# One extra home of 1 MB for an early weight row, and another order and grain of loads and products in the last two expert blocks

### What does this kernel compute?

```python
def expert_block(args):
    xb, e = args
    hup = xb @ w_up[e] + b_up[e]                    # w_up[e]: 1024 x 2048, 8 MB
    glu = jnp.minimum(hup[:, 0::2], SWIGLU_LIMIT)
    lin = jnp.clip(hup[:, 1::2], -SWIGLU_LIMIT, SWIGLU_LIMIT)
    act = glu * jax.nn.sigmoid(SWIGLU_ALPHA * glu) * (lin + 1.0)
    return act @ w_down[e] + b_down[e]              # w_down[e]: 1024 x 1024, 4 MB
...
out = jnp.zeros_like(xf).at[row_tok].add(ys * row_w[:, None].astype(ys.dtype))
```

### Which lines change?

The first row of each partition in up tile 0 of expert 1 (1 MB in all) gets a home of its own, in four rooms of 256 KB that are free at that time; it is loaded in four pieces during the output projection and the router, ahead of the first block. The second row goes where the first went before, and expert 2's second row of tile 0 goes where that of expert 1 went; expert 2's first row of tile 0 follows by itself once block 1 has used its tile 0. Blocks 1 and 2 on TensorE and the loads of blocks 2 and 3 on SyncE leave their loops. The block before the last uses its up tiles in the order 2, 3, 0, 1 as the last one does. In the last block the last up tile and the last down tile are loaded in two halves that TensorE waits for separately; the last up tile is used row by row, the selection is turned after the second up tile, and the two halves of the previous block's scatter go behind the up products and behind the turned activations. The output of a block and its turned activations change rooms, and the last block has rooms of its own for its turned activations and its turned selection. VectorE makes the row selection of block 0 a little later, in another room.

```diff
             return tile.rearrange("p (r n j) -> p n r j", r=4, n=2)[:, n]
+        ahead_row = [at(152, 512), at(154, 512), at(144, 512), at(158, 512)]
         bup = at(156, 512)
-        bsel = at(158, SLOTS)
+        bsel = at(149.25, SLOTS)
         bdn = at(194, 512)
         xg = at(192, KT, SLOTS)
         glu_t = at(136, 4 * P)
...
         act_s = lin_t
         sig_t = at(140, 4 * P)
         actT = at(142, 4, 2, SLOTS)
-        y_s = at(144, 4 * P)
+        actT_last = at(144, 4, 2, SLOTS)
+        y_s = at(142, 4 * P)
         selw = at(146, TT, P)
         swT = at(147, TT, P)
+        swT_last = at(148, TT, P)
         selg = at(197.5, TT, SLOTS)
         R1 = at(192, TT * E)
...
                     load_up_tile(0, 0, 0, k)
                 for j in downs_after.get(i, ()):
                     load_dn(0, 0, 0, j)
+            def load_row(dst, e, r):
+
+                return sp.dma_start(dst, w_up[e, 0:2 * P, :].rearrange("(p r) (h n) -> r p h n", r=2, h=2)[r])
+
+            def load_ahead_part(q):
+
+                sp.dma_start(ahead_row[q], w_up[1, 0:2 * P, 512 * q:512 * q + 512]
+                             .rearrange("(p r) n -> r p n", r=2)[0]).then_inc(s["ahead_in"], 16)
+
             sp.wait_ge(s["mixed"], 4)
+            load_ahead_part(3)
             load_up_tile(1, 1, 1, SHARED + 1)
             load_dn(1, 1, 1, 0)
             sp.wait_ge(s["out_ps"], 3)
...
             load_dn(1, 1, 1, 1)
             sp.wait_ge(s["out_ps"], 5)
             load_up_tile(1, 1, 1, SHARED)
+            load_ahead_part(2)
+            sp.wait_ge(s["lg_ps"], 2)
+            for q in range(2):
+                load_ahead_part(q)
             def load_up(b, e, parity, order=ORDER):
...
-            for r in range(2):
-                if r == 0:
-                    sp.wait_ge(s["row_used"], 1)
-                else:
-                    sp.wait_ge(s["up_used"], 1)
-                sp.dma_start(up_w[1][0][:, r], w_up[1, 0:2 * P, :].rearrange("(p r) (h n) -> r p h n", r=2, h=2)[r])\
-                    .then_inc(up_in[1][0], 16)
+            sp.wait_ge(s["row_used"], 1)
+            load_row(up_w[1][0][:, 0], 1, 1).then_inc(s["ahead_in"], 16)
+            sp.wait_ge(s["up_used"], 1)
+            load_row(up_w[0][0][:, 1], 2, 1).then_inc(up_in[0][0], 16)
             for nth, j in enumerate(ORDER_0[1:]):
                 sp.wait_ge(s["up_used"], nth + 2)
                 if j < SHARED:
...
                 else:
                     load_up_tile(2, 2, 0, j)
             load_downs(2, 2, 0)
+            sp.wait_ge(s["up_used"], UT + ORDER.index(0) + 1)
+            load_row(up_w[0][0][:, 0], 2, 0).then_inc(up_in[0][0], 16)
+            sp.wait_ge(s["up_used"], UT + ORDER.index(1) + 1)
+            load_up_tile(2, 2, 0, 1)
+            load_ahead(3, 3, 1)
+            load_downs(3, 3, 1)
+            load_up(3, 3, 1)
+            load_ahead(4, 4, 0)
+            load_downs(4, 4, 0)
             sp.wait_ge(s["table_in"], 16)
...
-            with sp.Fori(2, TURN, 2) as b:
+            with sp.Fori(4, TURN, 2) as b:
...
             last = expert_of(last_b)
-            load_up(last_b, last, 1)
-            load_downs(last_b, last, 1)
+            sp.wait_ge(s["up_used"], UT * last_b - UT + ORDER_LAST.index(0) + 1)
+            load_up_tile(last_b, last, 1, 0)
+            sp.wait_ge(s["up_used"], UT * last_b - UT + ORDER_LAST.index(1) + 1)
+            for r, arrived in enumerate((s["up_tail"], up_in[1][1])):
+                sp.dma_start(up_w[1][1][:, r], w_up[bass.ds(last, 1), 2 * P:4 * P, :]
+                             .rearrange("o (p r) (h n) -> r p (o h) n", r=2, h=2)[r]).then_inc(arrived, 16)
+            sp.wait_ge(s["dn_used"], DT * last_b - 2 * DT + 1)
+            load_dn(last_b, last, 1, 0)
+            sp.wait_ge(s["dn_used"], DT * last_b - 2 * DT + 2)
+            for half, arrived in enumerate((s["dn_tail"], dn_in[1][1])):
+                sp.dma_start(dn_w[1][1][:, 2 * half:2 * half + 2], w_dn[bass.ds(last, 1), 4 * P:8 * P, :]
+                             .rearrange("o (p q r) n -> q p (o r) n", q=2, r=2)[half]).then_inc(arrived, 16)
...
                 transposes([(B[2][:, P * j:P * j + P], xrow[:, P * j:P * j + P]) for j in range(4)])\
                     .then_inc(s["xg_ps"], 1)
-            def scatter(last=False):
-                for t in range(TT):
+            def scatter(tokens=range(TT), turned=swT, last=False):
+                for t in tokens:
                     for n in range(2):
                         r = slice(64 * n, 64 * n + 64)
-                        product = pe.matmul(B[4 + 2 * t + n][:, :], swT[r, t, :], y_s[r, :], start=False,
+                        product = pe.matmul(B[4 + 2 * t + n][:, :], turned[r, t, :], y_s[r, :], start=False,
                                             stop=last, skip_group_check=True)
                         if last:
                             product.then_inc(s["summed"], 1)
+
+            def turn_selection(b):
+
+                pe.wait_ge(s["dsel"], b + 1)
+                transposes([(B[3][:, P * t:P * t + P], selw[:, t, :]) for t in range(TT)])\
+                    .then_inc(s["swt_ps"], 1)
...
-            def expert_block(b, parity, first=False, last_block=False):
+            def expert_block(b, parity, first=False, ahead=False, next_to_last=False, last_block=False):
                 pe.wait_ge(s["xg"], 1 if first else b + 2)
-                order = ORDER_0 if first else ORDER_LAST if last_block else ORDER
+                order = ORDER_0 if first else ORDER_LAST if last_block or next_to_last else ORDER
                 for j in order:
                     if first and j == 1:
                         pe.wait_ge(s["xg"], 2)
-                    if j < SHARED:
-                        pe.wait_ge(up_in[parity][j], 16 * b + (32 if j == 0 and not first else 16))
+                    if last_block and j == order[-1]:
+                        pass
+                    elif j < SHARED:
+                        if ahead and j == 0:
+                            pe.wait_ge(s["ahead_in"], 80)
...
                     by_row = [(r, n) for r in range(2) for n in range(2)]
                     by_bank = [(r, n) for n in range(2) for r in range(2)]
+                    rows = [[up_w[parity][j][:, r, q // 2, 512 * (q % 2):512 * (q % 2) + 512] for q in range(4)]
+                            for r in range(2)]
+                    if ahead and j == 0:
+                        rows = [ahead_row, rows[0]]
+                    if last_block and j == order[-1]:
+                        by_bank = by_row
+                        pe.wait_ge(s["up_tail"], 16)
                     for r, n in (by_bank if j == order[-1] else by_row):
+                        if last_block and j == order[-1] and (r, n) == (1, 0):
+                            pe.wait_ge(up_in[parity][j], 16 * b + 16)
                         for h in range(2):
                             last = pe.matmul(B[n][64 * h:64 * h + 64, :], xg[:, 2 * j + r, :],
-                                             up_w[parity][j][:, r, h, 512 * n:512 * n + 512],
+                                             rows[r][2 * h + n],
                                              start=False, stop=(j == order[-1] and r == 1),
                                              skip_group_check=True)
                         if first and j == 0 and (r, n) == by_row[1]:
                             last.then_inc(s["row_used"], 1)
-                        if j == order[-1] and (r, n) == by_bank[1]:
+                        if j == order[-1] and (r, n) == (1, 0):
                             last.then_inc(s["up_half"], 1)
                     last.then_inc(s["up_used"], 1)
+                    if last_block and j == order[1]:
+                        pe.wait_ge(s["ysb"], b)
+                        turn_selection(b)
                     if first and j == ORDER_0[1]:
                         turn_weights()
                 if first:
                     pe.wait_ge(s["gT"], 1)
+                elif last_block:
+                    scatter(tokens=(0,))
                 else:
                     pe.wait_ge(s["ysb"], b)
                     scatter()
-                pe.wait_ge(s["dsel"], b + 1)
-                transposes([(B[3][:, P * t:P * t + P], selw[:, t, :]) for t in range(TT)])\
-                    .then_inc(s["swt_ps"], 1)
                 if not last_block:
+                    turn_selection(b)
                     gather(b + 2)
...
                 transposes([(B[3][:, P * j:P * j + P], act_s[:, P * j:P * j + P]) for j in range(4)])\
                     .then_inc(s["aT2_ps"], 1)
+                if last_block:
+                    scatter(tokens=(1,))
                 if not last_block:
                     pe.wait_ge(s["glu_sb"], 2 * b + 2)
                     up_bias(b + 1)
                     turn_rows(b + 2)
                 pe.wait_ge(s["aT2"], b + 1)
                 for k in range(KT):
```

(37 more changed lines are left out.)

### What does the profiler show before the change?

How to read it: one execution, slowest core, us unless ns; L and a number is a source line. 1 busy time by engine, 2 the same in 40 slices (tenths; PEclk the granted TensorE clock), 3 DMA queues, 4 the chain that set the end, 5 groups by cost and what they waited for, 6 DMA issues and landing times.

```text
span 1150.5 us, 14360 instructions
## 1 busy us (share of the span) xinstructions
PE 1098.7 (95%) x5292; PEld 447.4 (39%) x5292; DVE 298.5 (26%) x803; ACT 166.2 (14%) x343; POOL 34.1 (3%) x51
## 2 busy tenths in 40 slices
PE   8999999999999999999999999999999999999997
PEld 4468877633333333333333333333333333333332
DVE  5987244151211111111111111111111111111111
ACT  3042440121111111111111111111111111111110
POOL 5120010000000000000000000000000000000000
PEclk9999999999999999999999999999999999999999
DMA  7743587989999999999999999999999999999995
GB/s 216 193 139 73 147 272 275 420 324 408 429 428 428 428 428 428 428 428 428 428 429 428 428 428 428 430 428 429 428 428 428 428 428 428 428 428 428 428 429 234
DMA packets 62710, 435.07 MB, mean 378 GB/s; under 512 B 19760, under 2 KB 28000, under 8 KB 37984
## 3 DMA queue, kind: packets, MB, share of 16 engines
q1 hardware_dynamic: 56912, 433.17, 92.0%
q0 software_dynamic: 608, 1.34, 0.5%
q10 hardware_dynamic: 5168, 0.27, 0.3%
HBM read 432.01 MB, written 1.57 MB: 377 GB/s over the span
## 4 chain that ended last, share of the span: by engine, by line
PE 54%; DMA 43%; DVE 2%; issue 1%; ACT 1%; SPq 0%; DVEq 0%; ACTq 0%
DMA arena<-in_w_up 42%; PE bank L1011 22%; PE bank L1049 8%; PE bank L600 5%; PE bank L638 4%; PE bank L584 3%; PE bank L975 2%; PE bank L960 2%; PE bank L914 2%; PE bank L811 1%; PE bank L823 1%; PE bank L840 1%; DMA arena<-in_w_in 1%; PE bank L770 1%; PE bank L902 1%
## 5 line engine op out<-in xcount | busy, mean ns | idle before, releaser
L1011 PE MATMUL bank<-arena 128*64 128x512 f32 x2048 | 453.2, 594 | 33.2 <-DMA arena<-in_w_up 32.9
L1011 PEld LDWEIGHTS bank<-arena 128*64 128x64 f32 x2048 | 143.5, 137 | 336.4 <-issue 270.3
L1049 PE MATMUL bank<-arena 128*64 128x512 f32 x1024 | 226.8, 595 | 0.7 <-ACT arena L1301 0.7
L1739 DVE TENSOR_SCALAR arena<-bank 128x256 f32<-128x256 f32 x64 | 27.2, 424 | 503.7 <-PE bank L1011 503.7
L1049 PEld LDWEIGHTS bank<-arena 128*64 128x64 f32 x1024 | 70.7, 137 | 134.0 <-issue 133.1
L1294 ACT ACTIVATE arena<-arena 128x256 f32<-128x256 f32 x64 | 26.6, 417 | 461.8 <-DVE arena L1740 461.8
L584 PEld LDWEIGHTS bank<-arena 128*128 128x128 f32 (+1 forms) x450 | 49.2, 143 | 88.0 <-issue 82.6
L584 PE MATMUL bank<-arena 128*128 128x128 f32 (+1 forms) x450 | 75.3, 290 | 8.0 <-DMA arena<-in_x 4.8
L975 PE MATMUL bank<-arena 64*128 64x512 f32 x256 | 63.6, 615 | 0.7 <-ACT arena L1304 0.7
L960 PE MATMUL bank<-arena 128*64 128x512 f32 x248 | 60.1, 605 | 0.0
L600 PE MATMUL bank<-arena 128*128 128x512 f32 x128 | 57.7, 611 | 0.9 <-DMA arena<-in_w_in 0.9
(11 more groups left out here) (294 smaller groups left out, 516.7 us busy)
## 6 DMA issues: line engine op xcount, KB each, us to landing
arena<-in_w_up SPq DMA_DIRECT2D x127, 2048.0 KB, 25.5
arena<-in_w_down SPq DMA_DIRECT2D x64, 2048.0 KB, 27.1
arena<-in_w_in SPq DMA_DIRECT2D x16, 1024.0 KB, 5.7
arena<-in_w_out SPq DMA_DIRECT2D x4, 1024.0 KB, 6.0
arena<-in_w_proj_ssm SPq DMA_DIRECT2D x8, 256.0 KB, 5.9
arena<-in_w_proj_att SPq DMA_DIRECT2D x2, 1024.0 KB, 7.9
arena<-in_w_up SPq DMA_DIRECT2D x2, 1024.0 KB, 5.8
arena<-in_x SPq DMA_DIRECT2D x2, 512.0 KB, 4.5
```

The source lines that it names most:

```text
L1011: last = pe.matmul(B[n][64 * h:64 * h + 64, :], xg[:, 2 * j + r, :], up_w[parity][j][:, r, h, 512 * n:512 * n + 512], start=False, stop=(j ...
L1049: last = pe.matmul(B[3][64 * n:64 * n + 64, :], actT[:, k % 4, k // 4, :], dn_w[parity][k // 4][:, k % 4, 512 * n:512 * n + 512], start=(k ...
L1739: TS(part(glu_t, n), v[:, 0], LIMIT, None, ALU.min)
```

### What were the times without the change?

| quantity | value |
|---|---|
| time, median of 3 runs | 1152.62 us (1150.64 to 1152.72) |
| profiled execution: its own time | 1152.24 us |
| profiled execution: span | 1150.5 us |
| TensorE busy (PE) | 1098.7 us, 95% |
| VectorE, ScalarE, GpSimd busy | 298.5, 166.2, 34.1 us |
| bytes read from HBM | 432.01 MB, 377 GB/s over the span |
| DMA in the slices from 290 to 1120 us | 408 to 430 GB/s, mostly 428 |
| chain that ended last | PE 54%, DMA 43% |

### What did the forecast say?

From about 280 us the weight stream, at 428 GB/s, was taken to bound the kernel. Lead 1.4, freed waits 1.8 and scatter 0.4 sum to 3.6 us: 1152.6 to 1149.0 us, range 1146.6 to 1151.8.

### What happened to the run time?

Change in run time: -0.36%.

The changed kernel takes 1148.2 us (median of 9 runs, 1146.53 to 1149.85) against 1152.37 us (9 runs beside them): a ratio of 0.9964, 95% interval 0.9955 to 0.9972, so 4.2 us less (3.2 to 5.2). The profiled execution took 1149.85 us, the slowest of the nine, with a span of 1148.1 us.

What follows compares the result with a forecast made beforehand.

Steps and rivals of the forecast that it cites:

- The hole at 236 us takes the extra 1 MB: Stream at 236 to 238 us, moving 123 GB/s: the extra 1 MB goes there, worth 2.45 us at 428 GB/s.
- A part of it comes back at 276 us: Behind the 272 to 274 us dry stretch: a new hole of about 1.0 us, leaving 1.4 us of lead.
- TensorE waits for weights twice in nearly every block: From about 280 us: weight stream binds, TensorE waiting for an up tile twice in nearly every expert block.
- The two waits in the block before the last go: Block before the last: waits of 0.59 and 1.24 us for tiles 0 and 1 vanish once read last, saving 1.8 us.
- From there TensorE is the path: After those waits: weights stop soon after 1135 us; second down tile wanted only 3.5 us after 1136.31 us.
- 0.4 us from the split scatter: Last block: half the scatter fills waits of 0.56 and 0.69 us, less a later up-half release; 0.4 us gained.
- Early pieces push the first block back, 1155.5 us: Slower case at the start: four early pieces delay bias table and first experts' tiles by 2.45 us; slower 0.07.

### Why the prediction came out, step by step

The forecast was 3.6 us less, to 1149.0 us; measured were 4.2 us less (3.2 to 5.2), 1148.2 us. The cause is two gains of about the same size. The extra home gives the weight stream a lead from the start: 1.9 us by when tile 0 is ready near 1034 us, 1.7 us by the bytes moved around block 0, each over eight traces. And the last two blocks, from the first up product of the block before the last to the last block's first down product, take 2.0 us less: 47.43 to 45.42 us, in each of the three traces that have the whole of that part of the change, with the home or without it. Their sum, 3.7 to 3.9 us, lies inside the interval. With the extra home alone the kernel was 1.4 us faster (0.3 to 2.4), with the last two blocks' part alone 1.0 us (0 to 2.1). These times are too coarse to show that the gains add up; the sizes are those of the traces.

**The hole at 236 us takes the extra 1 MB: right.** The stream moved 362 GB/s there instead of 123, and 1.32 MB more between 230 and 260 us. Over all eight traces the two stretches up to 23 us behind the start of block 0 gain 1.04 MB, the size of the home; the early pieces first push 0.21 MB of other loads behind them.

**A part of it comes back at 276 us: right in mechanism, the term mis-sized.** The prediction expected a new hole of 1.0 us, because the load after 271.66 us shrinks to 1 MB and the next room comes one tile later, and a lead of 1.4 us. The hole came: 250 GB/s at 276 to 278 us where 434 had run, 0.86 us at 428 GB/s, in the first pair of traces; over all eight it is 0.31 MB or 0.73 us. The lead that remained was 1.7 to 1.9 us, not 1.4.

**TensorE waits for weights twice in nearly every block: misread.** In the kernel before, its 36 waits stand in 19 of 32 blocks, none before 461 us and none between 697 and 833 us. The sum does not suffer from it, since the stream runs at full rate all the same (428 to 430 GB/s in each slice of the page from 288 to 1122 us) and the lead near 515 us is still there near 1034 us.

**The two waits in the block before the last go: right, and worth more.** The waits were 0.59 and 1.24 us, and the block became 2.26 us shorter (29.36 to 27.10 us): 0.43 us more than the idle time, about 0.2 us for each stop. Here the idle time of a wait is a lower bound of what it costs.

**"From there TensorE is the path": this step failed as argued.** By the prediction no weight is late once tiles 0 and 1 of the block before the last are read last; it looked only at when the last down tile is wanted. With that new order alone, TensorE gains 2.26 us in that block and then stands 0.90 us in front of the last up tile of the last block, and the time does not change by more than the noise. With the home as well, but the last block as before, it stands there 1.62 us. That there is no such wait in the changed kernel is the work of the last block's part, which the prediction counted for the waits on ScalarE alone, with the row order as a cost: it is worth 0.87 us over the two blocks without the home (46.29 to 45.42 us) and 1.59 us with it (47.01 to 45.42 us). With all of the change but that last up tile loaded whole, a wait of 0.35 us returns and the two blocks take 46.00 us instead of 45.42. That kernel was 2.3 us faster than before (1.2 to 3.5) instead of 4.2; the trace accounts for 0.58 us of the difference, and the rest stays open.

**0.4 us from the split scatter: wrong in sign.** From the last block's first up product to its first down product it was 18.07 us and is 18.32 us. The two waits of 0.56 and 0.69 us for ScalarE did go, but the cost that the prediction set against them, the later release of the first half of the last up tile's products, is larger than it had it. Used row by row, the last up tile gives VectorE its first half only 0.74 us before the up products end (1129.22 to 1129.96 us); by bank it was 1.60 us (1130.47 to 1132.07 us). TensorE then waits 1.20 us for the gate, which VectorE applies. The lines, VectorE in the changed kernel and then before:

```profile
1129.22 0.42 DVE L1808 TENSOR_SCALAR arena<-bank 128x256 f32<-128x256 f32 x1 [17.87 <-PE bank L1064]
...
1131.48 0.75 DVE L1816 TENSOR_TENSOR arena<-arena 128x256 f32<-128x256 f32 x2
```

```profile
1130.47 0.42 DVE L1739 TENSOR_SCALAR arena<-bank 128x256 f32<-128x256 f32 x1 [16.51 <-PE bank L1011]
```

**Early pieces push the first block back, 1155.5 us: did not happen.** Block 0 started at 235.2 to 238.4 us in the five traces with the home and at 236.7 to 237.2 us in the three without, each time after the same 0.30 us wait for VectorE.

That the total came so close is in part luck, because the misses offset each other: 0.3 to 0.5 us more lead and 0.46 us more from the freed waits, against 0.65 us less in the last block (0.25 us lost instead of 0.4 gained). And the wait that the prediction overlooked, 0.90 us or more in front of the last up tile, was taken away by a part of the change that it had not counted for that.

### What carries over to other kernels?

When an order change removes a wait for a stream that is full, follow the saved time to the next transfer of that stream: TensorE arrives earlier at all that follows, and a transfer that was in time before can become the next wait. Cutting that one transfer in two lets the work start on the half that has landed (0.58 us here), and whether it pays is read from the landing against the need. An extra buffer at the start is worth the stream's idle time that it fills less the idle time that it opens behind it (here 1.04 MB less 0.31 MB), so look for the next moment at which the stream has no room.

### What did the hardware show beyond that?

The stream kept 428 GB/s from HBM for over 800 us on one core (the page's slices from 288 to 1122 us stand at 428 to 430). The Trainium skill, page "DMA: Bandwidth & Descriptors", section "Where 436 GB/s comes from", puts the ceiling of the ports at 435 GB/s, and the trace fits that, 1.6% below it. It also gives a core's half of an HBM stack's bandwidth as about 358 GB/s and says that this side binds for HBM to SBUF; the 428 GB/s measured on the one core here differ from that, and the measurement decides.

The last transfers do not end at once. In the kernel before, the rate falls over three windows, and with it the mean busy share of the 16 DMA engines, the number ahead of it (0.96 to 0.04):

```profile
1133.00:1134.00 1.00, 1.00 (x7) 0.21 (x3) 1.00 (x3) 0.40 (x1) 0.00 (x0) 1.00 0.96 410
1134.00:1135.00 1.00, 0.43 (x5) 0.23 (x3) 0.07 (x1) 0.38 (x1) 0.00 (x0) 1.00 0.78 328
1135.00:1136.00 1.00, 0.62 (x4) 0.38 (x4) 0.00 (x0) 0.34 (x1) 0.00 (x0) 1.00 0.31 131
1136.00:1137.00 1.00, 0.69 (x4) 0.34 (x6) 0.00 (x0) 0.26 (x1) 0.00 (x0) 1.00 0.04 16
```

So some of the 16 DMA engines end earlier than others. The Trainium skill, same page, section "Two DMAs through the same engine are not ordered", says that nothing orders DMAs across the 16 engines; the falling share agrees with that. TensorE could use the last up tile 11.3, 11.4 and 12.1 us after the last block's first product in the three kernels that load it whole behind the new order. That the engines' different ends cause this spread is not shown, but a forecast of this landing is not good to better than some 0.7 us.
